# Two stage barriers around an RG-LRU stage are taken out, its first block is split, and the output weights are loaded earlier

## What was changed

The two stages out 0 and rg no longer end in a barrier (`OPEN`). For block 0 of rg, two of the five products are issued ahead of the last two tiles' transposes, and the convolution and its cast are done in two halves of 1024 tokens. In block 7 two of the SiLU gate's products go to PSUM banks 0 to 3, and the last sum and product on VectorE are in two parts. The raw output weights and the gate row of out 1 lie in the place of `hT`, and are requested once the last product that reads `hT` is done; the scaled weights, the residual rows and the rest of out 1 lie in the places of rg buffers that are free by then.

```diff
+    OPEN = {plan.index(("out", 0)), plan.index(("rg",))}
...
+        if kind == "out" and ph[1] == 1:
+            L.raw = [hT_f32[:, 1024 * k:1024 * (k + 1)] for k in range(8)]
+            L.gate = hT_f32[:, 8192:10240].rearrange("p (c n) -> p c n", c=2)
...
-        return 14 * c + i + (1 if kind == "G" else 12 if c < 7 else 11)
+        return 14 * c + i + (1 if kind == "G" else 12 if c < 7 else 9)
+
+    def rg_silu_bank(c, i):
+
+        return psum[:, 1024 * i:1024 * (i + 1)] if c == 7 and i < 2 else rg_pair(rg_turn("S", c, i))
...  PE, out
             if l == 1:
+                q.wait_ge(*sg["rg_fin"].at(7))
+                q.wait_ge(*sg["rg_taken"].at((7, 0, 2, None)))
...
                         q.wait_ge(*sg["woutg"].at((p, c, k)))
+                        if l == 1 and k == 7:
+                            q.wait_ge(*sg["rg_y"].at((7, 0 if i < 8 else 1)))
...
-            if l == 0:
-                turn_tile(p, 18, L)
-                turn_tile(p, 19, L)
...  PE, rg, xb
+                if c == 0:
+                    q.wait_ge(*sg["hT_act"].at((p - 1, b)))
+                    q.wait_ge(*sg["hT_dve"].at((p - 1, b)))
+                    if b < 4:
+                        q.wait_ge(*sg["out_res"].at((p - 1, 18 + b // 2, b % 2)))
...
-            for b in (4, 0, 1, 2, 3):
-                if b == 4:
-                    wait_w(q, ("rg", 0))
+            xb(0, 0)
+            xb(0, 1)
+            turn_tile(p - 1, 18, before)
+            turn_tile(p - 1, 19, before)
+            for b in (2, 3, 4):
                 xb(0, b)
...
-            pe.drain().then_inc(*sg["phase_end"].up(("pe", p)))
-            pe.wait_ge(sg["phase_end"].sem, 5 * (p + 1))
+            if p not in OPEN:
+                pe.drain().then_inc(*sg["phase_end"].up(("pe", p)))
+                pe.wait_ge(sg["phase_end"].sem, stage_ends(p))
...  ACT, rg, tap
+                for b in range(4 if c == 0 else 0):
+                    q.wait_ge(*sg["rg_xmm"].at((c, b)))
+                    cols = RG_BLOCKS[b]
+                    act.activation(out=xc[:, cols], in_=psum[:, cols], func=AF.Identity, scale=cw[:, 2, c:c + 1],
+                                   bias=vt[:, V_CB + c:V_CB + c + 1]).then_inc(*sg["rg_tap"].up((c, (0, b))))
...  DVE, rg
+            def first_taps():
+                xc, last = L.xc[0], None
+                for h in range(2):
+                    q.wait_ge(*sg["rg_tap"].at((0, (0, 2 * h + 1))))
+                    t0, t1 = 1024 * h, 1024 * (h + 1)
+                    for j, o0, o1 in ((0, max(t0, 2), t1), (1, max(t0, 1), t1), (3, t0, min(t1, 2047))):
+                        if j == 3 and h == 0:
+                            q.wait_ge(*sg["rg_tap"].at((0, (0, 2))))
...
+                        ins = stt(xc[:, o0:o1], psum[:, o0 + j - 2:o1 + j - 2], cw[:, j, 0:1], xc[:, o0:o1], ALU.mult, ALU.add)
...
+            def last_y():
+                u, v_ = L.u[1]
+                for part, cols in ((0, slice(0, 1024)), (1, slice(1024, 2560))):
+                    q.wait_ge(*sg["rg_scan"].at((7, 1)))
+                    tt(u[:, cols], u[:, cols], v_[:, cols], ALU.add).then_inc(*sg["rg_sum"].up((7, part)))
+                    q.wait_ge(*sg["rg_sum"].at((7, part)))
+                    q.wait_ge(*sg["rg_taken"].at((7, 0, 2, None)))
+                    tt(yT_all[:, 7, cols], u[:, cols], L.gs[:, cols], ALU.mult).then_inc(*sg["rg_y"].up((7, part)))
+                    if part == 0:
+                        fin(7)
...
-            total(7)
-            y(7)
+            last_y()
...  POOL, rg, cast
+                if c == 0:
+                    for h in range(2):
+                        q.wait_ge(*sg["rg_xc"].at((0, (0, 0)) if h == 0 else (0, 0)))
+                        cols = slice(1024 * h, 1024 * (h + 1))
+                        pool.tensor_copy(out=L.xcb[:, cols], in_=L.xc[0][:, cols]).then_inc(*sg["rg_xcb"].up((0, (0, h))))
...  SP, out
+                q.wait_ge(*sg["rg_gmm"].at((7, 2, 0)))
+                load_gate(sp, 1)
+                for k in range(8):
+                    load_wout(sp, 1, k)
+                q.wait_ge(*sg["rg_v"].at((7, 1)))
+                q.wait_ge(*sg["rg_xcb"].at((7, 0)))
+                load(0)
+                q.wait_ge(*sg["rg_y"].at(6))
                 sp.dma_start(out=L.fg, in_=rows[:, 2048:3072]).then_inc(*sg["fg"].up(p, 16))
+                q.wait_ge(*sg["rg_mul"].at((7, 0)))
+                load(1)
+                q.wait_ge(*sg["rg_mul"].at((7, 1)))
+                load(2)
...  SP, rg
-            q.wait_ge(*sg["rg_v"].at((6, 1)))
-            q.wait_ge(*sg["rg_xcb"].at((6, 0)))
-            q.wait_ge(*sg["rg_y"].at(6))
-            load_gate(sp, 1)
-            for k in range(3):
-                load_wout(sp, 1, k)
```

More of the change, by code:

```diff
@@ L122, in build_once @@
     LA = Arena(nc, "phase", 27400)
-    hT_all = PA.bf16(8 * 2560).rearrange("p (k t) -> p k t", k=8)
+    hT_f32 = PA.f32(8 * 1280)
+    hT_all = hT_f32.bitcast(BF16).rearrange("p (k t) -> p k t", k=8)
     yT_all = PA.bf16(8 * 2560).rearrange("p (k t) -> p k t", k=8)
@@ L183, in build_once @@
         pass
+    RG_AT = dict(xc0=0, u00=2560, a1=5120, a2=7680, xcb=10240, gw0=11520, gw1=11776, gs=12032, xc1=13312, u01=15872, u10=18432, u11=20992, a0=23552, end=26112)
     def lay(ph):
@@ L239, in lay @@
             L.wm = [yT_all[:, 6 + n, 0:2048].rearrange("p (k n) -> p k n", k=8) for n in range(2)]
-        if kind == "out":
+        if kind == "out" and ph[1] == 0:
             L.gate = LA.f32(2048).rearrange("p (c n) -> p c n", c=2)
@@ L246, in lay @@
             L.stats = LA.f32(40)
[L247 to L251, removed]
-        if kind == "rg":
[L253 to L258, removed]
+            L.xn = [LA.bf16(1024) for _ in range(4)]
+        if kind == "out" and ph[1] == 1:
+            L.raw = [hT_f32[:, 1024 * k:1024 * (k + 1)] for k in range(8)]
+            L.gate = hT_f32[:, 8192:10240].rearrange("p (c n) -> p c n", c=2)
+            at = lambda name, n, shift=0: LA.t[:, RG_AT[name] + shift:RG_AT[name] + shift + n]
+            w0 = at("xc0", 4096).bitcast(BF16).rearrange("p (k n) -> p k n", k=8)
+            w1 = at("a1", 4096, 2048).bitcast(BF16).rearrange("p (k n) -> p k n", k=8)
+            L.woutg = [w0, w1]
+            L.fg = at("xc0", 1024, 4096)
+            L.xin = [at(name, 2048).rearrange("p (j n) -> p j n", j=2) for name in ("xc1", "a1", "u01")]
+            L.junk = at("xc1", 512, 2048).bitcast(BF16)
+            L.stats, L.fin = at("end", 40), at("end", 128, 64)
+        if kind == "rg":
+            at = lambda name, n: LA.t[:, RG_AT[name]:RG_AT[name] + n]
+            L.xc = [at("xc0", 2560), at("xc1", 2560)]
+            L.u = [[at("u00", 2560), at("u01", 2560)], [at("u10", 2560), at("u11", 2560)]]
+            L.a = [at(f"a{n}", 2560) for n in range(3)]
+            L.xcb, L.gs = at("xcb", 1280).bitcast(BF16), at("gs", 1280).bitcast(BF16)
+            L.gw = [at(f"gw{n}", 256).bitcast(BF16).rearrange("p (n j) -> p n j", j=128) for n in range(2)]
         return L
@@ L505, in at_o, with stage_ends @@
         return grid(banks[4 + hh])[:, 4 * (a % 2):4 * (a % 2) + 4, 16 * j:16 * j + 16]
+    def stage_ends(p):
+        return 5 * sum(n not in OPEN for n in range(p + 1))
     def rg_pair(n):
@@ L837, in out @@
                         q.wait_ge(*sg["out_res"].at((p, i - 2, half)))
+                    elif l == 1:
+                        q.wait_ge(*sg["rg_taken"].at((7, 0, i, None)))
                     for k in range(8):
                         q.wait_ge(*sg["woutg"].at((p, c, k)))
+                        if l == 1 and k == 7:
+                            q.wait_ge(*sg["rg_y"].at((7, 0 if i < 8 else 1)))
                         ins = pe.matmul(banks[2 * (i % 2) + half], lhsT=yT_all[:, k, 128 * i:128 * (i + 1)], rhs=L.woutg[c][:, k, 512 * half:512 * (half + 1)], start=k == 0, stop=k == 7)
@@ L843, in out @@
                     turn_tile(p, i - 2, L)
-            if l == 0:
-                turn_tile(p, 18, L)
-                turn_tile(p, 19, L)
         def rg(p, L):
             turns = []
+            before = lays[p - 1]
             def turn(sem, key):
@@ L867, in gates @@
             def gates(c, d, i):
-                q.wait_ge(*sg["rg_xcb"].at((c, i // 4)))
+                q.wait_ge(*sg["rg_xcb"].at((c, 1 if i == 4 else 0 if c else (0, i // 2))))
                 bk = turn("rg_taken", (c, d, i, i // 4))
@@ L875, in g @@
             def g(c, i):
-                bk = turn("rg_taken", (c, 0, i, None))
+                if c == 7 and i < 2:
+                    if i == 0:
+                        q.wait_ge(*sg["rg_xc"].at((c, 0)))
+                    bk = psum[:, 1024 * i:1024 * (i + 1)]
+                else:
+                    bk = turn("rg_taken", (c, 0, i, None))
                 for h in range(2 if i < 2 else 1):
```

(76 more changed lines are left out.)

## What the kernel has to compute

```python
def rmsnorm_mod(x): ...                     # rmsnorm(x) * (1 + scale) + shift

def odd_mixer(h, w_in, w_out, conv_w, conv_b, gate_w, gate_b, lam, s0):
    xb, g = jnp.split(h @ w_in, 2, axis=-1)
    xc = centred_dwconv(xb, conv_w, conv_b).astype(jnp.float32)
    xblk = xc.reshape(B, T, H_C, BW_C)      # 8 blocks of 128 channels
    for d in range(2):
        gates = jnp.einsum('bthi,ghij->gbthj', xblk, gate_w[d])...
        r = jax.nn.sigmoid(gates[0]); i = jax.nn.sigmoid(gates[1])
        log_a = -RG_C * r * jax.nn.softplus(-lam[d])
        a = jnp.exp(log_a)
        u = jnp.sqrt(-jnp.expm1(2.0 * log_a)) * (i * xc)
        hs, h_fin = linear_recurrence(a, u, s0[:, d])   # reversed in time for d == 1
    y = ((outs[0] + outs[1]) * jax.nn.silu(g)).astype(h.dtype)
    return y @ w_out, jnp.stack(finals, axis=1)

# around it, per layer l:
#   h = rmsnorm(x, norm_gain[l]) * (1 + sc) + sh ; x = x + gt * mixer(h) ; at the end y = rmsnorm(x, final_gain)
```

## The kernel as it stood

| | |
|---|---|
| median of 3 runs (lowest, highest) | 1374.07 us (1368.29, 1384.27) |
| profiled execution: time, span of its slowest core | 1374.9 us, 1373.4 us |
| spans of the 8 cores | 1354.0 to 1373.4 us |
| busy in the span: PE, DVE, ACT, POOL | 69%, 67%, 63%, 9% |
| chain that ended last: PE, DVE, issue, ACT, DMA | 29%, 23%, 16%, 16%, 12% |
| out 0: last tile's transposes start | 906.49 us |
| out 0: last evictions into `hT` start (ScalarE 2.79 us, VectorE 1.90 us) | 907.6 us |
| rg: first products, first gate products | 910.67 us, 933.98 us |
| rg, block 7: products of the SiLU gate | 1228.22 to 1235.3 us, and 1248.28 to 1251.5 us |
| rg, block 7: last product into `yT` ends | 1266.92 us |
| out 1: matmuls without a break from | 1279.50 us |
| granted clock 911 to 924, 924 to 934, 1267 to 1280, 1297 to 1315 | 0.79, 0.63, 0.50, 1.00 |

### Its profile

The page is one execution under the profiler, slowest core; times in us unless marked ns, Lnnn a source line. Parts: engine busy times, 40 slices in busy tenths (PEclk is TensorE's granted clock), DMA queues, the critical chain, the costliest instruction groups (busy, mean ns, idle before and its releaser), DMA issues.

```text
span 1373.4 us, 20364 instructions; the slowest of 8 cores (1354.0 to 1373.4 us)
## 1 busy us (share of the span) xinstructions
PE 948.3 (69%) x6481; PEld 450.9 (33%) x6481; DVE 915.6 (67%) x1444; ACT 869.4 (63%) x1299; POOL 126.3 (9%) x127
## 2 busy tenths in 40 slices
PE   1359878775875488886888769966665557751885
PEld 1234433333433234443443324432222222210332
DVE  2456668788887325454454457645898989998774
ACT  4677878796986624554655534436888897794232
POOL 0100101001010141120000100001112221010000
PEclk9999988797996799998998869988778888876798
DMA  9940213004030366587120767731111110002666
GB/s 291 249 88 5 27 14 36 9 5 39 1 36 5 31 116 61 65 106 91 44 32 0 171 171 241 216 100 16 20 20 20 20 20 1 4 1 86 249 216 231
DMA packets 111673, 108.17 MB, mean 79 GB/s; under 512 B 68880, under 2 KB 91600, under 8 KB 110800
## 3 DMA queue, kind: packets, MB, share of 16 engines
q0 software_dynamic: 79120, 29.37, 19.3%
q1 hardware_dynamic: 32448, 77.49, 17.4%
HBM read 108.39 MB, written 24.15 MB: 97 GB/s over the span
## 4 chain that ended last, share of the span: by engine, by line
PE 29%; DVE 23%; issue 16%; ACT 16%; DMA 12%; POOLq 1%; DVEq 1%; POOL 1%; ACTq 1%; SPq 0%
DVE phase L1222 10%; PE psum L750 7%; DVE phase L1214 7%; PE psum L570 7%; PE psum L840 5%; DVE phase L1225 3%; DMA phase<-w_mod 3%; PE psum L619 3%; DMA y_all<-phase 2%; DMA phase<-xres 1%; ACT phase L1181 1%; DMA o_k<-phase 1%; ACT persist L918 1%; ACT phase L1019 1%; ACT phase L1100 1%
## 5 line engine op out<-in xcount | busy, mean ns | idle before, releaser
L570 PE MATMUL psum<-persist 128*128 128x512 bf16 x1280 | 332.3, 414 | 136.0 <-ACT phase L1166 103.7
L1214 DVE TENSOR_TENSOR phase<-psum,phase 128x512 f32<-128x512 f32 (+4 forms) x228 | 154.1, 693 | 154.6 <-ACT phase L1102 63.1
L570 PEld LDWEIGHTS psum<-persist 128*128 128x128 bf16 x1280 | 130.2, 105 | 317.4 <-issue 203.1
L750 PE MATMUL psum<-persist 128*128 128x512 bf16 x640 | 159.6, 400 | 33.5 <-POOLq L1766 12.1
L840 PE MATMUL psum<-phase,persist 128*128 128x512 bf16 x640 | 154.5, 397 | 25.1 <-DVE phase L1214 25.1
L908 ACT ACTIVATE phase<-phase 128x1024 bf16<-128x1024 f32 x60 | 63.3, 1054 | 135.6 <-DVE phase L1214 127.8
L1222 DVE SCALAR_TENSOR_TENSOR phase<-phase,psum 128x128 f32<-128x128 f32 x304 | 105.1, 346 | 37.7 <-PE psum L655 6.6
L1214 DVE TENSOR_TENSOR phase<-phase 128x1024 bf16<-128x1024 f32 (+5 forms) x76 | 109.4, 1448 | 31.2 <-ACT phase L1181 25.5
L1222 DVE SCALAR_TENSOR_TENSOR phase<-psum,persist,phase 128x256 bf16<-128x256 f32 (+2 forms) x128 | 106.7, 877 | 22.3 <-ACT phase L1139 12.6
L1222 DVE SCALAR_TENSOR_TENSOR phase<-phase 128x512 bf16<-128x512 f32 (+3 forms) x84 | 96.7, 1182 | 18.8 <-ACT phase L1158 14.4
L1087 ACT ACTIVATE phase<-phase 128x768 bf16<-128x768 f32 (+1 forms) x64 | 50.1, 789 | 89.0 <-DVE phase L1214 88.8
(11 more groups left out here) (137 smaller groups left out, 1385.9 us busy)
## 6 DMA issues: line engine op xcount, KB each, us to landing
phase<-xall SPq DMA_DIRECT2D x20, 1024.0 KB, 13.8
xres<-phase SPq DMA_DIRECT2D x10, 1024.0 KB, 6.9
phase<-xres SPq DMA_DIRECT2D x10, 1024.0 KB, 6.7
y_all<-phase SPq DMA_DIRECT2D x10, 1024.0 KB, 8.5
phase<-w_mod SPq DMA_DIRECT2D x8, 1024.0 KB, 16.9
persist<-w_in_e POOLq DMA_DIRECT2D x32, 256.0 KB, 9.8
persist<-w_mod POOLq DMA_DIRECT2D x16, 512.0 KB, 8.0
phase<-pm SPq DMA_DIRECT2D x4, 1280.0 KB, 9.2
```

What stands on the lines that cost most here:

```text
L570: ins = pe.matmul(out, lhsT=w[:, k, c0:c0 + n], rhs=rhs_of(k), start=k == 0, stop=k == 7)
L750: ins = pe.matmul(bk, lhsT=w[:, k, c0:c0 + 128], rhs=hT_all[:, k, t0:t0 + 512], start=k == 0, stop=k == 7)
L1214: return dve.tensor_tensor(out=out, in0=in0, in1=in1, op=op)
```

## On the chip

Change in run time: -1.1%.

The kernel with the change takes 1355.0 us (median) against 1371.2 us of the kernel before in the same sessions: ratio 0.9893, 95% interval 0.9849 to 0.9937, so 9 to 21 us faster, 14.7 us at the point. All ratios are worked out from fast executions alone, while the medians take in slow ones too (here one of 1406.9 us), so two medians divided give a slightly different number. In the profiled executions the eight cores' spans go from 1354.0 to 1373.4 us before to 1332.9 to 1352.0 us after.

The account below looks back on a forecast made before the run. At two seams one chain of waits was taken to hold everything, so time removed there comes off the end. 1374 - 15 (entry) - 2 (exit) = 1357 us; likeliest 1358, range 1350 to 1366.

Parts of the forecast that it names:

- the sum: Whole kernel: 1374 us less 15 at the entry and 2 at the exit gives 1357 us.
- the entry term: Start of the RG-LRU stage after out 0: 15 us off the start of the steady blocks.
- Entry, up to the first gate: Block 0's start: ScalarE taps at 910.7, VectorE starts about 912.3, first gate products start at about 918.4 us.
- Entry, from the first gate to the steady blocks: Block 0's gates: second half cast by 922 us, when the gate products want it; 15 us off the steady blocks' start.
- the split into halves: Block 0's convolution: the first half of three passes takes half of 7.25 us, half a cast about 1 to 2.
- Entry, the two products ahead of the transposes: End of out 0: products 0 and 1 (16 products, about 3.5 us at full clock) fit before the last two transposes.
- Exit: End of the RG-LRU stage: early weight requests let the eight products end at about 1277.2 us, 2 us off.
- the two-part ending: Exit, VectorE's last sum and product in two parts: costs 0.5 us more, while the 0.35 us barrier goes.
- The stages in between and behind only shift: Eight channel blocks between the seams untouched; final stage, paced by store, read, store 9.0 us apart, only shifts.
- The feared growth of the store period: Final stage on eight cores: store period grows from 9.0 to 11 us, ten give back 20 us, time 1377.

## Looking back

### Why the prediction was right, and which of its terms was too large

Two marks are used here. The entry interval runs from the end of out 0's last residual add to VectorE's first 2560-wide product of block 0, the exit interval from the end of the last scan to the first reciprocal of out 1; both are medians of the eight cores.

**The cause.** The gain is that the RG-LRU stage's first five input products (40 matmuls) no longer stand on the chain between the last tile of the stage before and the first convolution. Before, PE began them only after every engine had met at the barrier, 0.3 us after the last eviction, and they took 11.6 us. With the barrier gone, 16 of them run before the last transposes and 24 beside the evictions. From the end of the last residual add, the long sequence's convolution begins 8.3 us later instead of 20.9. With this entry alone, and the exit as before, the kernel took 1358.5 us against 1369.8 (ratio 0.9901); with the exit alone the ratio was 0.998; with both 0.9893. The entry interval fell by 11.5 us. With no barrier but the convolution in one piece it still fell by 10.4, and with no barrier but both transposes ahead of all products by 10.9, so neither rearrangement by itself accounts for it; a kernel with the barrier taken out and neither of them was not run. Part of the 11.6 us is clock: PE had paused for 3.2 us, and the 40 matmuls ran at a granted clock of 0.75. In the changed kernel, where PE did not pause ahead of them, the same 40 took 9.0 us at 1.00.

**The direction and the size.** 1358 us was forecast and 1355.0 measured, inside 1350 to 1366. From 1374 the sum took 15 us off at the entry and 2 at the exit, 17 together. Against the before of the same sessions the ratio gives 14.7 us, and the two intervals 11.5 and 3.3. So the entry term was 3.5 us too large and the exit came out 1.3 larger, which in part made up for it. The kernel before took 1371.2 us in these sessions, 3 us less than the 1374 that the sum starts from; that the time landed so near is in part luck.

**Entry, up to the first gate: right.** The forecast put the convolution's start 8.6 us after the last residual add and the first gate product 14.7 us after it. The trace has 8.3 and 13.7. (From a convolution at 912.3, passes of 3.6 us and a cast of 1 to 2 us add up to 916.9 to 917.9, and not quite to the 918.4 that the forecast named.)

**Entry, from the first gate to the steady blocks: this step missed, by 3.5 us.** The forecast said that the second half is cast "when they want it", so that the gates go on without a stop, and booked 15 us. The first gate product indeed came some 16 us earlier (29.5 us after the residual add before, 13.7 after). But from it to VectorE's first 2560-wide product it took 13.2 to 14.7 us on the eight cores, against 8.7 to 9.9 before.

The second half was cast in time, 17.5 us after the residual add. The second pair of gate products, which needs the first half only, does not wait for a cast: it goes into the pair of PSUM banks that holds the short sequences' product, which VectorE frees last, as its convolution of the short sequences, first in the kernel before, now came after both halves. PE waited 4.1 us for it. Then the next block's first product, 3.3 us at a granted clock of 0.57 (mostly the 1.2 GHz level, after PE's idle time), stood ahead of the third pair; before, the same product took 2.5 us and ScalarE waited 0.2 us behind it. ScalarE, which reads the gate products, was idle for 2.75 us ahead of its second tanh and 2.40 ahead of its third.

Two further kernels show part of what this costs. With the convolution and cast in one piece the first gate came 5.4 us later and the entry was only 1.2 us longer; so the split into halves, booked with 3.6 us of passes, was worth a third of that. Taking the short sequences between the halves, and the next block's products later, brought the entry interval from 27.3 to 24.7 us. The 4.1 us wait was gone there, but the third pair of gate products waited 4.2 us for the second half's cast in its place, so the 2.6 us are more likely the product that no longer stood in front of the third pair; the two orders were changed in one kernel, and their shares stay open. It did not bring the end nearer either: the first exponential came 2.0 us later than with the change as made, because the next block's products now stood in front of the second direction's gates. Whether any order gives the whole 15 us is not shown.

**Entry, the two products ahead of the transposes: right to place, not worth a term.** With both transposes first and all five products behind them the entry was 0.6 us longer, within the spread of the cores. ScalarE begins its taps only after its own evictions, and by then the first product is done in either order; only its second tap waited, 0.95 us, with the transposes first.

**Exit: right.** Up to the end of VectorE's eight weight products, the stretch that the forecast was about, 2 us were forecast and 2.2 measured (17.9 to 15.7 us after the last scan, medians; 18.6 before on core 7, from whose rows the forecast was made). The products took 9.2 us without a gap, where the forecast had 9.8, and the two-part ending cost 0.4, where it had 0.5. With the requests made late and no barrier the products ended 17.9 us after the last scan, as before the change; so it is the requests. The exit interval fell by 3.3 us, but its other part, from the products' end to the first reciprocal, follows PE's granted clock: 7.6 us at 0.84, 8.9 at 0.72. It was 8.7 us before (median), 7.9 with the change, and 8.9 with the new exit and the entry as before, so what goes beyond the 2.2 us cannot be credited to the exit. The wait for the final gain's rows ahead of the first add, 2.75 us and more before the change, costs this path little: at a clock of 0.72 the part took 8.8 us with it and 8.9 without. With the new exit and the entry as before the kernel's ratio was 0.998 (interval 0.9958 to 1.0002), which is not clear of noise.

**The stages in between and behind only shift: right within 1 us.** From the first 2560-wide product of block 0 to the last scan it took 317.9 us before and 317.8 after. From the first reciprocal to the last row it took 77.9 us before and 77.6 after (medians), 77.6 and 78.5 in the mean of the cores. The feared growth of the store period from 9.0 to 11 us did not come; on the slowest core the last five gaps between stores have a mean of 9.8 us, against 9.4 before.

### What to carry to other kernels

A barrier costs little by itself (0.3 us here). What it costs is the work that could have run on an idle engine while another drains, and here that was 11.6 us of matmuls: look for the first long instruction after a barrier whose inputs were ready before it.

When a stage's first piece of work is split so that a consumer can begin early, follow the consumer's second step too. It may wait for a buffer that is freed in the old order, as the second pair of gate products did for a pair of PSUM banks. Taking one wait away can bring the next one forward: with the pair freed early, the next products waited as long (4.2 us) for a cast. An early start for one half of a stage is worth only what it brings the end of the whole block nearer (5.4 us at the first gate were 1.2 us at the entry mark); measure to that mark, not to the first one.

Where cores and executions differ by more than the effect, marks on each core's timeline told 1 or 2 us apart (27.3 against 28.5, 15.7 against 17.9), which the total time could not. Choose the mark so that no stretch at a changing clock lies inside: the same eight weight products ended 15.7 us after the last scan on all cores, but the first reciprocal behind them came 7.6 to 9.3 us later.

### What the runs showed of the hardware

A GpSimd cast of 2048 columns took 1.89 us in block 0, and 4.35 us in the block at 1001 us of the kernel before, where VectorE began a product of two SBUF operands 0.21 us earlier. These are the timeline's rows of the kernel before, core 7:

```profile
1000.83 2.81 DVE L1214 TENSOR_TENSOR persist<-phase 128x2560 bf16<-128x2560 f32 x1
1001.04 4.35 POOL L1746 CAST phase<-phase 128x2048 bf16<-128x2048 f32 x1 [6.49 <-DVE phase L1222]
```

The cast ends 1.75 us after VectorE's instruction does, close to its length alone. In the changed kernel both half casts of block 0 took 1.04 us each while VectorE was in the middle of passes that read one operand from PSUM; the forecast had allowed up to 2 us for each. The Trainium skill, page "SBUF — State Buffer", section "SBUF: two separate sides", says that the port pair which VectorE and GpSimd share is an exclusive lock: of a VectorE operation with two SBUF inputs and a GpSimd operation that reads SBUF, whichever starts first has it for the whole instruction, and the other is blocked. Both measurements agree with it.

The 8 MB that the change requests ahead of and during the last scans moved at a mean of 318 GB/s with the DMA engines 91% busy (1216 to 1242 us, core 3). The two 2048-column scans beside them, with a DMA share of 1.0, took 4.48 us each, as the same two did before at a share of 0.00. The same page and section say that a DMA and an engine's operation do not slow each other in SBUF; this trace agrees for those scans.
